# Modulation pieces let in at a closer spacing inside the gMLP stage

### What does this kernel compute?

```python
cond = silu(c)                                           # (B, D), D = 2048
for i in range(2):
    mod = (cond @ ada_w[i] + ada_b[i]).reshape(B, 3, 3, D)
    shift, scale, gate = mod[:, :, 0], mod[:, :, 1], mod[:, :, 2]
    x += 0.5 * gate[:, 0] * swiglu(rms(x) * (1 + scale[:, 0]) + shift[:, 0])
    x += gate[:, 1] * mixer_i(rms(x) * (1 + scale[:, 1]) + shift[:, 1])   # 0: gMLP, 1: convolution
    x += 0.5 * gate[:, 2] * swiglu(rms(x) * (1 + scale[:, 2]) + shift[:, 2])
return rms(x)

def gmlp(h):
    u, v = split(gelu(h @ w_in))          # 2048 columns each
    v = layer_norm(v); v = per_group(ws_causal @ v) + bs
    return (u * v) @ w_out
```

### What does the change do?

Inside the gMLP stage the spacing at which `tick` lets pieces in is 2.0 us, whether background work is queued or not. The hold, the demands and the counted times stay.

```diff
+ADA_GM_US = 2.0
...
+        self.in_gm = False
...
         self.now += us
-        self.ada_credit = min(3.0, self.ada_credit + us / (ADA_BG_US if self.bgq else ADA_US if self.ada_done(0, 0, 11) else ADA_FIRST_US))
+        self.ada_credit = min(3.0, self.ada_credit + us / (ADA_GM_US if self.in_gm else ADA_BG_US if self.bgq else ADA_US if self.ada_done(0, 0, 11) else ADA_FIRST_US))
...
         NCH = 9
+        self.in_gm = True
         self.emit("gws")
...
         self.out_tilewise(idx, lambda dq: ("go", 1, dq), 8, list(range(8, 16)), on_next, pre)
+        self.in_gm = False
```

### What did one profiled run look like?

The page is one execution under the profiler, slowest core; times in us unless marked ns, Lnnn a source line. Parts: engine busy times, 40 slices in busy tenths (PEclk is TensorE's granted clock), DMA queues, the critical chain, the costliest instruction groups (busy, mean ns, idle before and its releaser), DMA issues.

```text
span 4885.9 us, 100957 instructions; the slowest of 8 cores (4865.5 to 4885.9 us)
## 1 busy us (share of the span) xinstructions
PE 4435.1 (91%) x34392; PEld 3290.8 (67%) x34404; DVE 3055.4 (63%) x5482; ACT 1061.5 (22%) x2285; POOL 1171.5 (24%) x1354
## 2 busy tenths in 40 slices
PE   0499999998986989999999999998897599999998
PEld 0266877774554767877767877776575367877775
DVE  6447777764456567777747777776555424555556
ACT  1410111125303301111151111113434431110112
POOL 0100312224001312322242212223643132211220
PEclk9999999999998999999999999999998799999999
DMA  9777777876585668777748778876877735544443
GB/s 286 154 177 155 161 167 165 169 162 121 95 187 146 128 158 171 167 165 166 163 86 184 165 164 166 167 166 152 192 172 128 154 53 87 87 79 79 79 79 106
DMA packets 438224, 709.30 MB, mean 145 GB/s; under 512 B 86752, under 2 KB 128608, under 8 KB 437344
## 3 DMA queue, kind: packets, MB, share of 16 engines
q0 software_dynamic: 171424, 335.66, 42.8%
q1 hardware_dynamic: 266304, 367.18, 25.8%
HBM read 1006.66 MB, written 31.72 MB: 213 GB/s over the span
## 4 chain that ended last, share of the span: by engine, by line
PE 82%; DVE 5%; DMA 4%; issue 3%; ACT 2%; SPq 2%; POOL 1%; another core or an unknown queue 1%; DVEq 0%; ACTq 0%; POOLq 0%
PE bank L1309 39%; PE bank L1375 26%; PE bank L1326 11%; DVE SB L1647 3%; PE bank L1471 2%; PE bank L1413 2%; DMA SB<-adaw 1%; DMA SB<-wstream 1%; PE bank L1445 1%; POOL SB L1927 1%; SPq L2049 1%; PE bank L1385 1%; ACT SB L1501 1%; DMA SB<-gws 1%
## 5 line engine op out<-in xcount | busy, mean ns | idle before, releaser
L1309 PE MATMUL bank<-SB 128*128 128x264 bf16 x16912 | 1914.1, 276 | 7.9 <-DVE SB L1739 6.2
L1309 PEld LDWEIGHTS bank<-SB 128*128 128x128 bf16 x16912 | 1653.5, 98 | 259.1 <-issue 9.0
L1375 PE MATMUL bank<-SB 128*128 128x352 bf16 x9216 | 1428.1, 314 | 31.1 <-DMA SB<-wstream 12.0
L1375 PEld LDWEIGHTS bank<-SB 128*128 128x128 bf16 x9216 | 900.4, 98 | 512.5 <-issue 39.2
L1781 DVE SCALAR_TENSOR_TENSOR SB<-bank,SB 128x352 f32<-128x352 f32 x1248 | 722.9, 582 | 429.0 <-PE bank L1375 419.1
L1647 DVE SCALAR_TENSOR_TENSOR SB<-SB 128x512 f32<-128x512 f32 x1080 | 849.6, 787 | 62.7 <-DMA SB<-adaw 39.9
L1326 PE MATMUL bank<-SB 128*128 128x352 bf16 x4704 | 726.2, 316 | 29.0 <-ACT SB L1501 13.0
L1918 POOL DMA_DIRECT2D SB<-wstream x324 | 253.2, 782 | 1674.0 <-PE bank L1375 1035.2
L1326 PEld LDWEIGHTS bank<-SB 128*128 128x128 bf16 x4704 | 462.9, 99 | 276.2 <-issue 30.5
L1940 POOL TENSOR_TENSOR SB<-SB 128x264 bf16<-128x264 f32 x302 | 280.1, 928 | 1334.4 <-ACT SB L1533 1334.4
L1739 DVE TENSOR_TENSOR SB<-SB 128x1024 bf16<-128x1024 bf16 x604 | 411.1, 700 | 59.6 <-PE bank L1309 55.9
(11 more groups left out here) (94 smaller groups left out, 2180.5 us busy)
## 6 DMA issues: line engine op xcount, KB each, us to landing
SB<-wstream POOLq DMA_DIRECT2D x295, 1024.0 KB, 10.7
SB<-adaw SPq DMA_DIRECT2D x1152, 256.0 KB, 4.8
SB<-wstream POOLq DMA_DIRECT2D x32, 768.0 KB, 8.6
xspill<-SB SPq DMA_DIRECT2D x20, 704.0 KB, 5.0
SB<-xspill SPq DMA_DIRECT2D x20, 704.0 KB, 9.9
SB<-xT SPq DMA_DIRECT2D x3, 2816.0 KB, 27.0
outT<-SB SPq DMA_DIRECT2D x12, 704.0 KB, 3.3
SB<-hphase SPq DMA_DIRECT2D x48, 88.0 KB, 3.9
```

The costliest lines, as they stand in the source:

```text
L1309: ins = e.matmul(bank[z[0]][:, 0:TQ], lhsT=weights[:, kc, :], rhs=moving[:, kc, :], start=(opens and kc == 0), stop=(kc == 7), skip_group_ ...
L1375: ins = e.matmul(bank[y[0]][:, 0:TN], lhsT=pc[:, j * 512 + dcl * 128:j * 512 + dcl * 128 + 128], rhs=AB[:, chunks[j], ts_[ti]], start=(j = ...
```

### How long did it take before?

| | |
|---|---|
| runs, us | 4885.13, 5099.83, 5525.14 |
| profiled execution, us | 4887.48 |
| span of its slowest core, us | 4885.9 (cores 4865.5 to 4885.9) |
| mean granted TensorE clock | 0.961 to 0.975 |
| TensorE busy | 4435.1 us, 91% |
| VectorE busy | 3055.4 us, 63% |
| chain of work that ended last | PE 82%, DVE 5%, DMA 4%, issue 3% |
| pieces, SyncE's queue | x1152, 256.0 KB, 4.8 us to landing |
| accumulations L1647 | x1080, 849.6 us, mean 787 ns |

### Did it help?

New time over old: 0.9957, so close to no change.

The kernel became slightly faster: the ratio to the kernel before is 0.9957, with a 95% interval of 0.9939 to 0.9974, about 21 us of 4887. The profiled execution's slowest core took 4865.7 us (4885.9 before); the mean of its eight cores is 4850.6 us (4875.9 before).

A forecast was written before the change was run, and what follows sets the result against it. The prediction saw TensorE held twice by modulation pieces: 46.2 us at a demand, 12.4 us through the gelu of u. Its sum was 4885 - 20 + 2.4 + 2 - 3 = 4866 us, range 4842 to 4884.

The forecast's parts named there:

- 19 pieces at 1.05 us: At the demand after the gMLP's first output group: 19 of about 44 forced pieces move under matmuls, gaining 20 us.
- give-back: In stages behind the gMLP, the convolution last: pieces already done are missing there, giving back a few us, 3 in the sum.
- side costs: In the gMLP: 2.4 us more stall through the gelu of u, and perhaps 2 us for VectorE's extra pieces in the output.
- VectorE's wait of 26 us for the seventh piece: In the gMLP: its load sits behind eight reloads of x in SyncE's queue, holding TensorE 12.4 us through u's gelu.
- 2 us allowed for a busier VectorE: In the tilewise output: VectorE takes some 13 more pieces beside x updates and norms, for perhaps 2 us more.
- forecast way to a slower kernel: Denser loads delay reloads, weights and x updates; the 26 us wait grows 15 us or more, new output waits: about 4905 us.

### Why the prediction's time held and its sum did not

**The main cause, and it was the one forecast.** The kernel is faster because fewer modulation pieces are missing where the order of work demands them all, and TensorE stands still there while VectorE accumulates them one after another. The numbers here are of the mean core, that is, means over the eight cores of a profiled execution. With the closer spacing in the first half of the gMLP alone, the demand in the middle of the gMLP found 24 missing pieces instead of 43, TensorE's wait fell from 47.9 to 30.4 us, and the gMLP from 522.2 to 508.4 us. With the closer spacing but the pieces held back so that 42 were missing, the wait was 47.6 us again. The forecast of 19 pieces at 1.05 us, 20 us, measured 18.4 us with the whole change. The same mechanism worked at a second demand, which the prediction did not have.

**The step that failed: what the pieces do behind the gMLP.** The prediction put everything behind the gMLP at about -3 us, as a give-back of pieces that the later stages no longer have to take in. Measured, the stages between the gMLP and the convolution gave 16.2 us and the convolution took 3.5 us, -12.7 us together. The term hid two errors.

*A second demand was missed.* The prediction saw one demand. There is another, in the feed-forward stage behind, and before the change TensorE waited 17.0 us there; afterwards 1.5 us. The 10 pieces more that the second half of the gMLP lets in leave 1 missing instead of 10. With the closer spacing in that half alone, the wait was 1.5 us and the stretch from the gMLP's end to the convolution 17.7 us shorter, while the gMLP itself was 1.6 us longer. This demand's 15.5 us are more than half of the mean core's 25.3 us. It could have been read beforehand: on the slowest core the whole kernel's wait for modulation blocks was 171.8 us in 11 waits, 108.4 us of it in the first 300 us and 46.2 us in the gMLP, and the 17.2 us left over had no place in the sum.

*The give-back itself did not come.* The prediction took its 3 us off since some 13 pieces more would be done by the end of the gMLP (they were 10) and so be gone from later stages, the convolution last. The second demand evens the account: behind it the order of work stood at piece 577 before the change and at 578 after. The convolution became 3.5 us longer, not shorter. That is within the spread of its cores, 355 to 362 us before and 354 to 368 us after the change, and its cause was not isolated.

**The side costs were right in kind and put too low.** Six pieces are buffered, and the seventh, whose load stands behind the reloads of x in SyncE's queue, was to come one unit of 2.4 us earlier and cost as much more through the gelu of u. VectorE came to it 7 us earlier, and it landed 3.9 us earlier; the stall grew by 4.3 us on the mean core (6.0 to 10.3), 3.3 us on core 0. Holding the pieces back until the reloads had landed removed the stall on all eight cores, so it comes from pieces queued behind the reloads. In SyncE's timeline of the kernel before, the last three issues of reloads run from 1321.34 to 1349.99 us, the last alone for 19.1 us, and only then do the pieces' loads go out:

```profile
1321.34 28.65 SPq L2049 DMA_DIRECT2D SB<-xspill  x3
1350.09 22.01 SPq L1993 DMA_DIRECT2D SB<-adaw  x9
```

The Trainium skill, in "DMA: Bandwidth & Descriptors", section "Queues, rings and completion order", says that each DMA engine takes the descriptors of one ring in their order; this trace agrees as far as it goes: the last reload landed at 1366.1 us and the first piece at 1368.2 us. The six pieces issued behind the reloads took 17.0 to 18.1 us each to land, against a median of 4.8 us over the kernel. So VectorE's wait of 26 us for the seventh piece is about 8 us until its load was issued and 18 us until it landed. The 2 us allowed for a busier VectorE in the second output part measured 2.9 us, waits of the matmul that sums the squares for the next norm.

**Why the time came out.** The forecast was -18.6 us. By its own terms the mean core gives -18.4 + 4.3 + 2.9 + 3.5 = -7.7 us, and the second demand, left out of the sum, brings -15.5 us: -23.2 us, beside 25.3 measured. The slowest core of the profiled executions gained less than the mean, 20.2 us. So executions at 4860.84 to 4867.27 us met the forecast of 4866 us in part by luck: a missed gain of 15.5 us was covered by a side effect of the wrong sign, larger costs, and a slowest core that gained less. The forecast way to a slower kernel, late loads that hold up x updates, did not come at 2.0 us; with the spacing at 1.5 us its first signs did, 5.8 us of waits for x updates.

### What carries over to other kernels?

Where background work is paced by a counted time and some step later demands all of it, list every such demand with the number of missing items, before and after: the wait goes by that number (here about 1 us per piece between 24 and 43 pieces), and each demand settles the account for everything behind it. Check that the waits of one kind in the stages looked at add up to their total over the whole kernel. Pacing faster pays only while the items land in time: 2.0 us took 18.4 us off the first demand's wait; 1.5 us took off another 10.2 us, and yet the mean core gained no more than with 2.0 us (25.7 against 25.3 us under the kernel before), as VectorE then waited for the items themselves, on one core 11.4 us in a stretch of 60 us where it had been 1.3.

### What did the hardware show beyond that?

- A missing piece costs more the fewer there are. On the mean core the waits were 47.9 us for 43 pieces, 29.5 us for 24, 19.3 us for 8, 17.0 us for 10 at the second demand, and 1.5 us for 1. A part that is not paid per piece would explain it, such as the pieces let in shortly before that VectorE has not yet reached, or the close of a block; no run separates these.
- The granted clock stood at 0.50, the lower of its two levels (1.2 of 2.4 GHz), while TensorE waited for 15 to 16 us at a time at the demand, and rose once it was busy again. Before the change the windows of 20 us from 1460 us on read 0.50, 0.50, 0.91 and 1.00, after it 0.51, 0.81 and 1.00. The Trainium skill, in "TensorE: Matmul & The Clock Gate", section "Part 1: The HAM clock gate", names the same two levels for an idle and a busy array, and the trace agrees.
- The stall behind the reloads differs between cores that run the same program: 2.1 to 13.0 us before and 5.0 to 15.7 us after.
